# Forget attention with its mask on GpSimd, its query blocks last to first and its row of sums in one pass, and two weight splits moved earlier

## The diff under test

It has five parts.

1. The mask is no longer added by PE. POOL adds it in place to the diagonal block of `crep`, for both heads at once (`mask_row`, 32 instructions of 128x256 elements). For this the query blocks run last to first: row u needs the mask on key block u only, and a block that carries the mask may not be read by a later row. So masking block u waits for the maxima of block u+1, and the maxima of block u wait for its mask.
2. The jobs are u = 3, then 2, then 1 and 0.
3. `c_row` becomes an fp32r matmul over 48 rows, the high parts in rows 0 to 15 and the low parts in rows 32 to 47, with a picker that has a one for both. DVE builds the low rows and the picker once.
4. DVE splits slabs 0 and 1 of `fox_w_out` ahead of phase 9 and no longer behind it.
5. In the mixer the split of slab 11 (and of 19) moves ahead of the four merges, and each output tile of `w_out`'s half 0 waits only for what it reads or overwrites; the wait for all merges now stands between half 0 and half 1.

```diff
                         for j in range(2):
-                            all_merged = lambda m: pe.wait_ge(m_m, 24)
-                            slab_products(pe, ring, 18 + 2 * j, bank[j:8:2], *tm((mh, mgr)), m_w, 4 * j + 4, before=all_merged)
+                            first_merged = lambda m: pe.wait_ge(*((m_yf, 8), (m_m, 12), (m_t, 5), (m_t, 7))[m])
+                            all_merged = lambda half, m: pe.wait_ge(m_m, 24) if (half, m) == (0, 3) else None
+                            slab_products(pe, ring, 18 + 2 * j, bank[j:8:2], *tm((mh, mgr)), m_w, 4 * j + 4, before=first_merged, after=all_merged)
...
-                            for q in (9, 10):
+                            for q in (9, 10, 11):
                                 ring.split(dve, q, i, 8)
                             for m in range(4):
                                 dve.wait_ge(m_pr, i * 16 + (12 + m + 1))
...
-                            ring.split(dve, 11, i, 8)
...
-            JOBS = ((0, 1), (2,), (3,))
+            JOBS = ((3,), (2,), (0, 1))
...
+            MASKED = {3: 1, 2: 2, 1: 3, 0: 4}
...
-                                pe.wait_ge(g_a, 4)
+                                pe.wait_ge(g_d, 13)
...
-                            nc.tensor.matmul(xb[:], ident[0:NA, e:e + 1].broadcast_to([NA, P]), ncT[:], start=True, stop=True).then_inc(f_c, 1)
+                            nc.tensor.matmul(xb[:], pickr[:, e:e + 1].broadcast_to([32 + NA, P]), ncr[:], start=True, stop=True).then_inc(f_c, 1)
...
-                                    nc.tensor.matmul(sbk[a][:, o:o + w], qkf[r, n % 2, 0, u * P:(u + 1) * P], qkf[r, n % 2, 1, 0:w], start=True, stop=False)
-                                for a in range(2):
-                                    last = nc.tensor.matmul(sbk[a][:, o + u * P:o + w], ident, att[:, 1, :], start=False, stop=True)
+                                    last = nc.tensor.matmul(sbk[a][:, o:o + w], qkf[r, n % 2, 0, u * P:(u + 1) * P], qkf[r, n % 2, 1, 0:w], start=True, stop=True)
...
-                            for u in JOBS[j]:
+                            for u in reversed(JOBS[j]):
...
+                        def mask_row(n, u):
+
+                            if u == 3:
+                                pool.wait_ge(f_cs, 2 * n + 2)
+                            else:
+                                pool.wait_ge(f_mx, 8 * n + 2 * (3 - u))
+                            c = crep[:, n % 2, :, u * P:(u + 1) * P]
+                            nc.gpsimd.tensor_tensor(c, c, att[:, 1, :].unsqueeze(1).broadcast_to([P, 2, P]), ALU.add).then_inc(f_mk, 1)
+
                         for n in range(N):
+                            if n >= 1:
+                                mask_row(n - 1, 3)
+                                mask_row(n - 1, 2)
                             pool.wait_ge(f_sm, n + 1)
                             nc.gpsimd.tensor_tensor(ss[:, 1, :], ss[:, 0, :], small[:, 3, :], ALU.add).then_inc(f_rs, 1)
                             pool.wait_ge(f_rs, 2 * n + 1)
                             nc.gpsimd.tensor_tensor(ss[:, 2, :], ss[:, 1, :], half[:, 0:16], ALU.pow).then_inc(f_rs, 1)
+                            if n >= 1:
+                                mask_row(n - 1, 1)
+                                mask_row(n - 1, 0)
+                        for u in (3, 2, 1, 0):
+                            mask_row(N - 1, u)
...
-                            for u in JOBS[j]:
+                            for u in reversed(JOBS[j]):
                                 b = (u * (u + 1)) // 2
                                 o = (b - blocks[j][0]) * P
+                                dve.wait_ge(f_mk, 4 * n + MASKED[u])
...
+                            if p == N + 1:
+                                for q in range(2):
+                                    ring.split(dve, q)
                             if att_:
                                 maxima(p - 2, 0)
...
+                                link(nc.vector.memset(ncr[:].bitcast(F32), 0.0))
+                                link(nc.vector.tensor_tensor(pickr[:], ident[0:32 + NA, 0:NA], ident[0:32 + NA, 32:32 + NA], ALU.add))
                             if more:
                                 fox_low(dve, p + 1, 0)
                                 fox_low(dve, p + 1, 1)
+                            if p == 0:
+                                dve.wait_ge(g_a, 4)
+                                link(nc.vector.scalar_tensor_tensor(ncr[32:32 + NA, :], ob[0:NA, :], -1.0, ncr[0:NA, :].bitcast(F32), ALU.mult, ALU.subtract))
                         store_out(N - 1)
-                        for q in range(2):
-                            ring.split(dve, q)
```

More of the change, by code:

```diff
@@ L1887, in fox_heads @@
                 st = sb(ph, "fox_stats", [P, 3, 2, TX])
+                pick = sb(ph, "fox_row_picker", [32 + NA, NA])
+                ncr, pickr = rounded(ncT), rounded(pick)
                 qkf = sb(ph, "fox_qk_fm", [P, 2, 2, SEQ])
@@ L1896, in fox_heads @@
                 g_w, g_mm, g_d, g_a = (sem("forget_" + x) for x in "weights products dve_chain act".split())
+                f_mk = sem("fox_row_masked")
                 with nc.Block() as block:
@@ L2107, in forget @@
                                 act.wait_ge(g_mm, 3)
-                                nc.scalar.mul(ncT[:], ob[0:NA, :], -1.0).then_inc(g_a, 1)
+                                act.wait_ge(g_d, 12)
+                                nc.scalar.mul(ncr[0:NA, :], ob[0:NA, :], -1.0).then_inc(g_a, 1)
                         act.wait_ge(s_hc, 96)
@@ L2259, in fox @@
                 oh = sb(fs, "fox_out_high", [P, KT, SEQ])
-                ncT = sb(fs, "fox_minus_c", [NA, SEQ])
+                ncT = sb(fs, "fox_minus_c", [32 + NA, SEQ])
                 h = sb(fs, "fox_h_fm", [P, KT, SEQ])
```

## The computation

```python
proj = h @ w_in
q, k = rms_norm of its first two quarters, per head;  v, gate = the other two
f_logit = proj[..., 4 * INNER:] + b_f
c = jnp.cumsum(jax.nn.log_sigmoid(f_logit), axis=1)
...
s = jnp.einsum('bqhd,bkhd->bhqk', qi, k) * scale
s = s + ci[..., None] - c_k[:, :, None, :]
s = jnp.where(key_pos[None, :] <= q_pos[:, None], s, -jnp.inf)
o = jnp.einsum('bhqk,bkhd->bqhd', jax.nn.softmax(s, axis=-1), v)
...
x = x + (o * jax.nn.silu(gate)) @ w_out
```

```python
y = (gates[:, :, 0] * (fourier_mix(f_in) @ w_fourier) + gates[:, :, 1] * (o @ w_dn)) @ w_out
```

## Baseline

| | |
|---|---|
| median of three runs | 2559.32 us (2559.1 to 2567.21) |
| the profiled execution | 2556.26 us, of which span 2554.5 us |
| PE / DVE / ACT / POOL busy, share of the span | 92% / 53% / 36% / 22% |
| mean granted PE clock | 0.971 of full |
| last stretch of the mixer | PE idle from 1044.05 to 1052.46 us |
| forget attention, phases 0 to 7 / phase 8 / phase 9 and splits | up to 1776.44 / to 1799.01 / to 1826.35 us |

### One profiled run, no edit

One profiled execution on the slowest core, in us unless ns is written; L12 is line 12 of the kernel. 1 busy time (PEld: TensorE's weight loads), 2 busy tenths in 40 slices (PEclk: granted clock), 3 DMA queues, 4 the chain that ended last, 5 costly groups with the idle time before them and its releaser, 6 DMA issues. The chain is left out here.

```text
span 2554.5 us, 37875 instructions
## 1 busy us (share of the span) xinstructions
PE 2360.5 (92%) x14748; PEld 1844.7 (72%) x14748; DVE 1363.7 (53%) x2347; ACT 909.4 (36%) x2015; POOL 563.2 (22%) x432
## 2 busy tenths in 40 slices
PE   5999999999977999879999989999799999999889
PEld 3556666566555677658888868887589989999767
DVE  3555655665564334379996243443355455555554
ACT  3332332333232100033333244555145565555422
POOL 0424432442442000043442010111011101111123
PEclk9999999999988999989999999999899999999889
DMA  7111120111011132123332312220032212222112
GB/s 269 50 47 36 49 63 19 57 57 41 16 50 56 47 116 99 66 66 99 100 99 99 117 34 68 65 67 34 20 95 75 75 50 75 75 75 76 57 51 83
DMA packets 222164, 178.32 MB, mean 70 GB/s; under 512 B 11988, under 2 KB 197059, under 8 KB 218847
## 3 DMA queue, kind: packets, MB, share of 16 engines
q1 hardware_dynamic: 221536, 176.32, 22.1%
q10 hardware_dynamic: 511, 0.37, 0.0%
HBM read 174.57 MB, written 2.10 MB: 69 GB/s over the span
## 5 line engine op out<-in xcount | busy, mean ns | idle before, releaser
L244 PE MATMUL bank<-dsw_slabs_r,dsw_h_high_r 128*128 128x384 f32 x1536 | 402.6, 343 | 5.2 <-ACT dsw_h_fm_r L2312 2.6
L771 PE MATMUL bank<-h_fm,slab_ring 128*128 128x512 f32 (+1 forms) x768 | 303.0, 526 | 9.0 <-DVE inverse_t L1263 6.5
L244 PEld LDWEIGHTS bank<-dsw_slabs_r,dsw_h_high_r 128*128 128x128 f32 x1536 | 272.3, 189 | 14.9 <-issue 8.5
L244 PE MATMUL bank<-dsw_slabs_r,dsw_h_fm_r 128*128 128x384 f32 x768 | 258.3, 336 | 0.0
L771 PEld LDWEIGHTS bank<-h_fm,slab_ring 128*128 128x128 f32 x768 | 136.6, 193 | 102.4 <-issue 88.6
L1761 DVE SCALAR_TENSOR_TENSOR ffn_gated_fm<-ffn_grid,ffn_conv_columns,ffn_gated_fm 128x512 f32<-128x512 f32 x176 | 194.8, 1107 | 7.7 <-ACT ffn_gated_fm L1718 2.2
L244 PE MATMUL bank<-ffn_h_high_r,slab_ring_r 128*128 128x512 f32 x480 | 152.2, 395 | 6.4 <-POOL ffn_h_fm_r L618 3.6
L1809 DVE TENSOR_TENSOR dsw_slabs_r<-dsw_slabs,dsw_slabs_r 128x1536 fp32r<-128x1536 f32 x48 | 84.4, 1758 | 118.2 <-ACT dsw_slabs_r L1804 118.0
L244 PEld LDWEIGHTS bank<-dsw_slabs_r,dsw_h_fm_r 128*128 128x128 f32 x768 | 144.7, 188 | 0.0
L220 DVE CAST slab_ring_r<-slab_ring 128x2048 fp32r<-128x2048 f32 (+1 forms) x32 | 37.0, 1156 | 185.0 <-DMA slab_ring<-in_w_in 66.1
L244 PE MATMUL bank<-fox_slabs_r,fox_h_high_r 128*128 128x384 f32 x512 | 133.7, 342 | 2.0 <-DVE fox_h_fm_r L605 2.0
(11 more groups left out here) (462 smaller groups left out, 5280.6 us busy)
## 6 DMA issues: line engine op xcount, KB each, us to landing
dsw_slabs<-in_dsw_w_in SPq DMA_DIRECT2D x144, 256.0 KB, 4.1
slab_ring<-in_w_in SPq DMA_DIRECT2D x52, 512.0 KB, 3.7
slab_ring<-in_w_ada SPq DMA_DIRECT2D x16, 1024.0 KB, 4.9
fox_slabs<-in_fox_w_in SPq DMA_DIRECT2D x64, 256.0 KB, 4.2
slab_ring<-in_w_up SPq DMA_DIRECT2D x30, 512.0 KB, 4.3
ada_slabs<-in_w_ada SPq DMA_DIRECT2D x4, 2048.0 KB, 14.6
ffn_third_slab<-in_w_up SPq DMA_DIRECT2D x14, 512.0 KB, 4.2
slab_ring<-in_w_down SPq DMA_DIRECT2D x14, 512.0 KB, 4.3
```

The source lines that it names most:

```text
L244: last = nc.tensor.matmul(o, w[i], a[j], start=start and n == 0, stop=stop and n == 2)
L771: last = nc.tensor.matmul(bank[bk][:, o:o + cols.stop - cols.start], w[:, j, k, :], hT[:, k, cols], start=(k == 0), stop=(k == KT - 1))
```

## Timing with the edit

Change in run time: -1.5%.

| | before | after |
|---|---|---|
| median | 2560.82 us (four runs beside it) | 2522.68 us (2520.93 to 2526.62, four runs) |
| profiled span | 2554.5 us | 2521.0 us |
| mean granted PE clock | 0.971 | 0.971 |

The ratio is 0.9849, with a 95% interval of 0.9833 to 0.9865. The forecast was 2522 us.

A forecast was written before the change was run, and what follows sets the result against it. PE was taken to bound phases 5 to 7, the chain phases 8 and 9. Terms 15.6 + 10.5 + 1.0 + 1.6 + 6.9 + 2.0 = 37.6 us off 2556.26 gave 2518.7, plus 0.12% 2522 us; range 2513 to 2535 us.

The forecast's parts named there:

- Masks 15.6 and row 10.5 us: Forget attention: 24 masks off PE at 0.65 us in phases 2 to 7; 14 fp32r rows saving 0.75 us in phases 1 to 7.
- PE stays the limit: Attention phases: PE still sets the time as a phase shrinks from 36.4 to 32.3 us.
- The slack of about 6 us: Last job of a phase: some 12 us less 1 us available, against a chain estimated at 5 to 6 us.
- The rival: Eight attentions: POOL's mask is the new bound at about 6.5 us each, phase over 37 us, time 2567 us; chance 0.03.
- POOL's mask 0.77 us: Attention masks on POOL: a 128x256 addition costs 0.77 us, on the line between two measured POOL rows.
- Phases 8 and 9, 1.0 and 1.6 us: Last two attention phases: shorter chain gains 1.0 us in phase 8 and 1.6 us in phase 9.
- Splits 6.9 us: Slabs 0 and 1: splits moved into DVE's idle time ahead of phase 9 just fit and gain 6.9 us.
- Mixer 2.0 us: Mixer's output product: half 1 starts earlier despite DVE's 8 us wait for slab 19; gain 2.0 us, between 0 and 2.8.
- the full 2.8: Mixer: half 1 of `w_out` begins at 1063.7 instead of 1066.5, a gain of 2.8 us before any clock loss.
- POOL and DVE hold each other up: Phases 8 and 9: DVE's scaling stands still during eight masks, 6 us at most, time 2528 us; chance 0.05.
- the two rows against it: Scaling on DVE took 1.01 us at 1783.12 beside POOL's power and 1.01 us at 1804.57 without it.

The follow-up runs named there:

- experiment 6: The changed kernel with one unused power of 128x16 on POOL ahead of each mask: 2535.99 us, ratio 0.9904.
- experiment 7: The changed kernel with two unused powers of 128x16 on POOL ahead of each mask: 2613.27 us, ratio 1.0204.
- experiment 9: experiment 1 with 23 unused fp32r matmuls added on PE in each of phases 8 and 9, and one added PE wait: 2513.33 us, ratio 0.9812.
- experiment 8: The changed kernel with the splits of slabs 0 and 1 behind `store_out` again: 2529.7 us, ratio 0.9873.
- experiment 2: The changed kernel with both mixer edits undone, the early split and the finer waits: 2524.13 us, ratio 0.9854.
- experiment 1: The changed kernel with the mixer's split of slab 11 (and 19) back behind the four merges, finer waits kept: 2512.58 us, ratio 0.9807.
- experiment 4: The changed kernel with the mask as two PE matmuls again and none on POOL; reversed order and fp32r row kept: 2544.28 us, ratio 0.9936.
- experiment 5: The changed kernel with masks on PE and the row of sums in float32 again; reversed order, early splits and mixer edits kept: 2556.54 us, ratio 0.9989.

## Afterwards

### Why the prediction was right, term by term

- **Masks 15.6 and row 10.5 us, together 26.1.** The trace gives 26.5 in phases 0 to 7, and a phase of 32.16 us where 32.3 was forecast. Each price depends on the neighbour. Masks are worth 36.41 - 33.84 = 2.57 us a phase beside a float32 row, as predicted (4 x 0.65), and 3.02 beside an fp32r one; the row is worth 1.22 or 1.68 us (predicted 1.5). The prediction read masks beside a float32 row and took 0.30 us for an fp32r row, between the 0.21 us (1.05 - 0.84) and the 0.43 us (1.05 - 0.62) that it costs behind scores and behind a mask. So the sum came out.
- **PE stays the limit.** It has no idle time in phases 2 to 7. The slack of about 6 us was read rightly: PE reached the last job's transposes in one phase at 1678.97 while DVE's scaling had ended at 1671.8, 7.2 us earlier. DVE does wait for masks, but harmlessly: 5.1 us, at most 0.9 each, in the six phases. Experiments 6 and 7 bracket the limit between 3.7 and 6.7 us a mask. The rival put break-even with the kernel before at about 6.5; the time beyond it was underrated, since at 6.7 us the kernel was 2613 us and not 2567.
- **POOL's mask 0.77 us:** 763 ns on the mean of the 32.
- **Phases 8 and 9, 1.0 and 1.6 us.** The trace gives 0.1 and 0.9. This is the step that was mis-sized. Its pieces were costed at the clock of before, and the clock was lower. Before, phase 9 began at a granted clock of 1.00, and DVE's first maximum came 2.44 us after its start; the forecast took 1.3 us off that. Now the first 8.21 us of the phase run at 0.50, the four records of the wide scores take 2.08 us where they took 1.13 us in phase 6, and the maximum comes at 2.13 us: 0.3 us won in place of 1.3. Experiment 9 gives the clock back and with it 1.6 and 1.5 us, so the clock hid more than the missing 1.6 us. The prediction had looked at the clock only for a gain.
- **Splits 6.9 us:** 6.9 in the trace, 6.9 in experiment 8. They fit with 2.2 us to spare, where the prediction saw 7.3 us of room for 7.0.
- **Mixer 2.0 us:** 1.2 in the trace, 1.1 to 1.4 in experiment 2. The wait for slab 19 was 7.63 us (predicted 8), PE's waits 3.04, 1.09 and 1.75 (predicted 3.5, 1 and 2). Half 1 began 2.6 us sooner (43.9 us after the start of the last group, 46.4 before), near the full 2.8. The clock took the rest: its first tile reached ACT 4.36 us after that start, at a granted clock of 0.66, where it took 3.0 us before and 12 x 0.23 = 2.8 us was reckoned. And experiment 1 shows what the edit left behind: 10 us by the medians and 8.8 by the trace, with the split in its old place.
- **POOL and DVE hold each other up** was a rival with 0.05, tied to DVE's scaling. The price was far smaller than its 6 us, but the mechanism is there, and the two rows against it could not tell: they had the scaling beside POOL's power, not beside a mask. In the changed kernel the masks mostly fall beside other work, and the scalings of phases 8 and 9 are as long as before (1.01 us at 1765.87). But the norm is held up in six of eight pairs, and in a seventh it holds up the mask (last section). That is off the path in phases 2 to 7. In phase 8 the scaling and the maxima behind the norm start late by it, 0.5 us at most.

The terms sum to 35.6 us by the trace where 37.6 were forecast; the medians are 38.1 us apart and the spans 33.5. The agreement with 2522 us to 1 us is therefore partly chance.

### What to carry to other kernels

When an edit lets one engine start earlier, look at what is queued ahead of the work that the others wait for: here a split moved ahead of four merges stood 7.6 us at a load, and the same edit without it was worth 10 us more by the medians. Price an instruction by the start of the next one, beside the neighbours that it will have, for two savings side by side need not add. And where PE is not the bound, look at the granted clock of the stretch on both sides: here a lower one took back part of what the shorter chain won. The number of matmuls alone did not set it.

### What the runs showed of the hardware

DVE's operations on SBUF tiles and POOL's mask can hold each other up. In the changed kernel's phase 8, DVE's and POOL's timelines:

```profile
1760.29 1.74 DVE L2229 TENSOR_TENSOR fox_qk_tm<-fox_qk_tm,fox_norm_work 128x1024 f32<-128x1024 f32 x1 [1.45 <-POOL fox_norm_work L2178]
1762.14 0.75 DVE L2211 TENSOR_SCALAR fox_scores<-fox_scores,fox_stats 128x384 f32<-128x384 f32 x2
```

```profile
1760.22 0.72 POOL L2169 TENSOR_TENSOR gate_rows<-gate_rows,attention_masks 128x256 f32<-128x256 f32 x1
```

The norm starts as POOL's mask does. All eight instances of this line, with the shortest, middle and longest duration in ns, first of the changed kernel and then of experiment 4, which has no mask on POOL:

```profile
L2229 DVE TENSOR_TENSOR fox_qk_tm<-fox_qk_tm,fox_norm_work x8: 1221/1752/1757, 1536.8 to 1760.3; 128x1024 f32<-128x1024 f32 x8
```

```profile
L2222 DVE TENSOR_TENSOR fox_qk_tm<-fox_qk_tm,fox_norm_work x8: 1220/1224/1226, 1538.9 to 1781.0; 128x1024 f32<-128x1024 f32 x8
```

It takes 1.75 us in place of 1.22, so 0.53 of the mask's 0.72 us are lost to it. The Trainium skill has it in GPSIMD Engine Reference, where Specifications names contention with DVE on the SBUF interface when DVE reads two inputs from SBUF; this trace agrees.

Two SBUF inputs are not needed for it. The scaling reads one tile and a column of factors, and in experiment 6, where the added power delays the mask, the two meet in six of eight attentions. The first row has the scaling beside POOL's power, the others beside the mask:

```profile
1559.82 0.88 DVE L2217 TENSOR_SCALAR fox_scores<-fox_scores,fox_stats 128x512 f32<-128x512 f32 x2
...
1593.72 1.45 DVE L2217 TENSOR_SCALAR fox_scores<-fox_scores,fox_stats 128x512 f32<-128x512 f32 x2
1593.76 0.72 POOL L2175 TENSOR_TENSOR gate_rows<-gate_rows,attention_masks 128x256 f32<-128x256 f32 x1
```

The scaling loses 0.57 us to a mask of 0.72. It also goes the other way. Where DVE's norm had begun first, in the changed kernel's phase 2, it kept its 1.22 us and the mask took 1.65 us, running into the next scaling too (1.03 us at 1567.14 where the others of its kind take 0.75):

```profile
1565.81 1.22 DVE L2229 TENSOR_TENSOR fox_qk_tm<-fox_qk_tm,fox_norm_work 128x1024 f32<-128x1024 f32 x1
1565.98 1.65 POOL L2169 TENSOR_TENSOR gate_rows<-gate_rows,attention_masks 128x256 f32<-128x256 f32 x1 [0.47 <-DVE fox_stats L2197]
```

POOL's power does none of this: no scaling beside it was longer than without it.

The second thing is the granted clock. In the stretches of phases 8 and 9, in which PE waits anyway, the changed kernel had 0.76 and 0.75, and 23 more matmuls in each gave 1.00, with the longer list of work ending sooner. With the masks on PE (experiment 4) it was 0.92 and 0.90. But more work is no sure remedy: with the row of sums in float32 as well (experiment 5) it was 0.67 and 0.74. What differs is also where PE's waits fall, and these runs don't separate the two.
